# Row maxima of an mLSTM chunk: spread by TensorE, or through DRAM and a broadcasting load

## The edit

The three bf16 parts, the selection matrix and its four products go. SyncE stores the four rows of M to DRAM as soon as they stand, waits for that store, and issues two loads that broadcast them into EM on all 128 partitions. VectorE sets the mask after the rotary steps (`m_mask`), from EM in SBUF. The decays are rows of their own, turned by a small transpose, and VectorE adds them in pairs. Some semaphores are shared or renamed.

```diff
+        def spread_maxima(sp, n):
+
+            sp.wait_ge(E["rows_scan"], keep(sp, n + 1))
+            sp.dma_start(maxima_d[:, :], rM).then_inc(E["m_spread"], 16)
+            sp.wait_ge(E["m_spread"], keep(sp, 48 * n + 16))
+            for o in range(2):
+                sp.dma_start(EM[:, 2 * o:2 * o + 2, :], maxima_d.rearrange("(i o) t -> o i t", o=2)[o].partition_broadcast(P)
+                             ).then_inc(E["m_spread"], 16)
...
                 if more:
+                    spread_maxima(sp, n)
                     next_x(n, c, "p_ready", n)
                     turn_probs(sp)
...
                         sp.dma_start(w_out_sb[:, ks, :], A["w_out"][layer].rearrange("(k p) n -> p k n", p=P)[:, ks, :]
                                      ).then_inc(w_out_loaded[i], 16)
+                    spread_maxima(sp, n)
                     sp.wait_ge(E["p_ready"], n)
                     turn_probs(sp)
...
             def spread_rows(n):
                 pe.wait_ge(E["rows_ready"], n + 1)
-                for g in range(4):
-                    MM(T[1][:, g * P:(g + 1) * P], slot3[:, g, :], thirds[0:96, :], start=True, stop=True)
-                MM(T[0][:, P:P + 2], const4("parity"), dR, start=True, stop=True)
-                TR(T[0][:, 0:P], rowsP[:], ident).then_inc(E["tok_psum"], 1)
+                TR(T[0][:, 0:P], rowsP[:], ident)
+                TR(T[0][:, P:P + 4], decay_rows[:], ident[0:4, 0:4]).then_inc(E["tok_psum"], 1)
...
                 af(rE3, rmt, ACT.Exp, scale=-1.0)
                 cp(cA, rA)
-                cp(thirds[32:36, :], second[:])
...
                 rs_(V.tensor_tensor_scan(rM, rA, rA, mprev, ALU.max, ALU.max))
-                rs_(V.tensor_scalar(first_third, rM, -1.0, None, ALU.mult))
                 V.tensor_scalar(nML, rM[:, P - 1:P], -1.0, None, ALU.mult)
-                rs_(V.scalar_tensor_tensor(rest, rM, -1.0, first_third, ALU.mult, ALU.subtract))
-                V.tensor_tensor(rmt, rb, rM, ALU.add)
-                rs_(V.tensor_copy(second[:], rest))
-                rs_(V.tensor_tensor(last_third, rest, second[:], ALU.subtract))
-                V.memset(small_p[:, 114:115], 0.0).then_inc(E["rows_scan"], 1)
+                V.tensor_tensor(rmt, rb, rM, ALU.add).then_inc(E["rows_scan"], 1)
...
-                V.tensor_scalar(dR, const4("pair"), rE2[:, P - 1:P], None, ALU.mult).then_inc(E["rows_ready"], 1)
+                V.tensor_scalar(decay_rows[:], const4("parity"), rE2[:, P - 1:P], None, ALU.mult).then_inc(E["rows_ready"], 1)
...
-                V.tensor_copy(tok_p[:], T[0][:, 0:160].rearrange("p (q c) -> p q c", c=32)[:, :, 0:4])
-                V.tensor_tensor(EM, heads(T[1]), const("mask").unsqueeze(1).to_broadcast([P, 4, P]),
-                                ALU.add).then_inc(E["em_masked"], 1)
+                V.tensor_copy(tok_p[:], T[0][:, 0:160].rearrange("p (q c) -> p q c", c=32)[:, :, 0:4]
+                              ).then_inc(E["tok_read"], 1)
+
+            def m_mask(n):
+                dve.wait_ge(E["m_spread"], keep(dve, 48 * n + 48))
+                V.tensor_tensor(EM, const("mask").unsqueeze(1).to_broadcast([P, 4, P]), EM,
+                                ALU.subtract).then_inc(E["em_masked"], 1)
...
             def m_keys(n):
-                dve.wait_ge(E["em_masked"], n + 1)
+                dve.wait_ge(E["tok_read"], n + 1)
+                V.tensor_tensor(tdec, tdecays[:, 0::2], tdecays[:, 1::2], ALU.add)
...
                 tokens(n)
                 rope(n, NBLK * n + 4)
+                m_mask(n)
                 m_keys(n)
                 dve.wait_ge(E["rope_ready"], n + 1)
                 part_probs(n)
```

More of the change, by code:

```diff
@@ L85 @@
                      ("mask_s", 64), ("dmat_s", 256), ("inter_s", 4), ("tail_s", 4), ("full_s", 2),
-                     ("own", 8), ("own4", 4), ("one", 1), ("slot3", 256), ("past", 128), ("past_t", 32)])
+                     ("own", 8), ("own4", 4), ("one", 1), ("past", 128), ("past_t", 32)])
 C4, N4 = layout([("parity", 128), ("pair", 2), ("slot", 4), ("ones", 128), ("keep", 64), ("drop", 64),
@@ L128, in shape_constants @@
     put("one", np.ones(P))
[L129 to L133, removed]
     i = np.arange(P)
@@ L228, in build @@
         ps_d = nc.dram_tensor("ps_d", (TS, IN_COLS), F32, kind="Internal").ap()
+        maxima_d = nc.dram_tensor("maxima_d", (M_HEADS, CHUNK), F32, kind="Internal").ap()
         toep = nc.dram_tensor("toep", (A_HEADS, COPIES * TOEP), F32, kind="Internal")
@@ L279, in build @@
         rowsP = sb("rowsP", [P, P])
-        thirds = sb("thirds", [P, P], BF16)
-        second = sb("second", [4, P], BF16)
+        decay_rows = sb("decay_rows", [4, P])
         sm4 = sb("sm4", [4, 8])
@@ L369, in build @@
         ident_loaded, table_loaded = map(sem, ["ident_loaded", "table_loaded"])
-        toep_psum, toep_sb, toep_stored = map(sem, ["toep_psum", "toep_sb", "toep_stored"])
+        toep_made, toep_stored = map(sem, ["toep_made", "toep_stored"])
         def load_layer(eng, layer):
@@ L629, in build @@
                  "oT_psum", "oT_ready", "o_psum", "o_read", "mixa_ready", "proj_done", "proj_evac",
-                 "rows_psum", "rows_abs", "rows_ln", "rows_scan", "rows_exp", "rows_ready", "tok_psum", "em_masked",
+                 "rows_psum", "m_spread", "tok_read", "rows_abs", "rows_ln", "rows_scan", "rows_exp", "rows_ready", "tok_psum", "em_masked",
                  "em_ready", "mqk_psum", "mqk_ready", "mS_psum", "wM_ready", "m_inter_read", "kw_ready",
@@ L638, in build @@
         c_head = Chain("dve_head", 10, UNIT_STEPS)
-        c_rows = Chain("dve_rows", 9, UNIT_STEPS)
+        c_rows = Chain("dve_rows", 5, UNIT_STEPS)
         c_attn = Chain("dve_attn", 9, UNIT_STEPS)
@@ L675, in mix_count @@
             return 16 * (layer * MIX_TILES[mix_place(t)] + t // 3 + 1)
-        fgain_loaded = sem("fgain_loaded")
         c_tok = Chain("dve_tok", 2)
@@ L686, in build @@
         p_rows = mix_pair.rearrange("p (s h c) -> p s h c", s=2, h=A_HEADS)
-        tE2, tA, tE3, tE4, tdec = (tok_p[:, i, :] for i in range(5))
+        tE2, tA, tE3, tE4, tdecays = (tok_p[:, i, :] for i in range(5))
         sq = sc_xr2[:, 0:512]
@@ L700, in build @@
         rf, ri, rlf, rb = (EM[0:4, i, :] for i in range(4))
[L701 to L704, removed]
+        rab = rex
+        mprev, nML = sm4[:, 0:1], sm4[:, 1:2]
+        tdec = small_p[:, 120:122]
         def slot_banks(width):
@@ L762, in store_toeplitz @@
         def store_toeplitz(sp):
-            sp.wait_ge(toep_sb, 1)
+            sp.wait_ge(toep_made, 2)
             sp.dma_start(bass.AP(toep, 0, [[COPIES * TOEP, A_HEADS], [TOEP, COPIES], [1, TOEP]]),
@@ L846, in prompt_sp @@
                 keep_sample(p)
+                if p == (2 if layer else 3):
+                    spread_maxima(sp, N0)
                 if p == 3:
@@ L877, in unit @@
                         sp.dma_start(final_g, A["final_norm_gain"].unsqueeze(0).partition_broadcast(P)
-                                     ).then_inc(fgain_loaded, 16)
+                                     ).then_inc(gain_loaded, 16)
                     for i, b in enumerate(("mqk", "mvo")):
@@ L996, in start_pe @@
             pe.wait_ge(table_loaded, 32)
-            nc.tensor.matmul(B[0][0:A_HEADS, 0:TOEP], tab, oneh, start=True, stop=True).then_inc(toep_psum, 1)
+            nc.tensor.matmul(B[0][0:A_HEADS, 0:TOEP], tab, oneh, start=True, stop=True).then_inc(toep_made, 1)
         def prompt_transpose(pe, n):
@@ L1241, in prompt_pe @@
                     pe.wait_ge(E["proj_evac"], P0 + 7)
-                    pe.wait_ge(E["em_masked"], n + 1)
                     m_turn()
@@ L1246, in prompt_pe @@
             m_out(n)
-            pe.wait_ge(E["em_masked"], n + 1)
+            pe.wait_ge(E["tok_read"], n + 1)
             pe.wait_ge(E["mqk_ready"], n + 1)
@@ L1573, in prompt_act @@
                 block_sum(act, layer, 3)
-                act.wait_ge(toep_psum, 1)
-                cp(gt, B[0][0:A_HEADS, 0:TOEP]).then_inc(toep_sb, 1)
+                act.wait_ge(toep_made, 1)
+                cp(gt, B[0][0:A_HEADS, 0:TOEP]).then_inc(toep_made, 1)
                 block_hi(act, layer, 2)
@@ L1781, in start_dve @@
             V.memset(neg, MASKED)
-            V.memset(thirds[:], 0.0)
             V.memset(rowsP[:], 0.0).then_inc(E["cleared"], 1)
@@ L2400, in output_dve @@
             if last_layer:
-                dve.wait_ge(fgain_loaded, 16)
+                dve.wait_ge(gain_loaded, 16 * (DEPTH + 1))
             for at in range(2 * TILES):
```

## The computation

```python
def step(carry, xs):
    C, n, m = carry
    qc, kc, vc, ic, fc = xs
    b = jnp.cumsum(fc, axis=-1)
    d_log = jnp.where(causal, b[..., :, None] - b[..., None, :] + ic[..., None, :], -jnp.inf)
    g = b + m[..., None]
    m_t = jnp.maximum(g, jnp.max(d_log, axis=-1))
    w_intra = jnp.exp(d_log - m_t[..., None]) * jnp.einsum('bhtd,bhsd->bhts', qc, kc)
    w_inter = jnp.exp(g - m_t)
    ...
    m_new = m_t[..., -1]
    decay = jnp.exp(b[..., -1] + m - m_new)
    w_s = jnp.exp(b[..., -1:] - b + ic - m_new[..., None])
    C_new = decay[..., None, None] * C + jnp.einsum('bhs,bhsd,bhse->bhde', w_s, kc, vc)
```

## The kernel as it stood

| what | before |
| --- | --- |
| time, median of 3 runs | 1962.51 us (1961.45 to 1963.09) |
| the profiled execution | 1964.97 us, span 1963.2 us |
| TensorE busy | 1903.3 us, 97% of the span |
| VectorE, ScalarE, GpSimd busy | 85%, 46%, 15% |
| one steady chunk, 430.0 to 477.4 us | TensorE 47.40 of 47.40 us, VectorE 43.13, ScalarE 22.38 |
| granted TensorE clock in it | 1.00 |
| TensorE waiting for VectorE at the selection products | 1.9 us in all, 5 times |
| load of half the output weights, 2048 KB | x4, 8.0 us to landing |

### Its profile

One profiled execution on the slowest core, in us unless ns is written; L12 is line 12 of the kernel. 1 busy time (PEld: TensorE's weight loads), 2 busy tenths in 40 slices (PEclk: granted clock), 3 DMA queues, 4 the chain that ended last, 5 costly groups with the idle time before them and its releaser, 6 DMA issues.

```text
span 1963.2 us, 38591 instructions
## 1 busy us (share of the span) xinstructions
PE 1903.3 (97%) x13950; PEld 1055.3 (54%) x13950; DVE 1666.1 (85%) x4128; ACT 896.7 (46%) x2374; POOL 303.7 (15%) x288
## 2 busy tenths in 40 slices
PE   6999999999999999999999999999999999999998
PEld 3555555555555555444455555555555555554443
DVE  7898999989998999665478989998998999988776
ACT  7844445544445446232166454445444444562100
POOL 3011111111111121020011111111111111111100
PEclk9999999999999999999999999999999999999999
DMA  9222222222222225897642223222222222358652
GB/s 338 59 45 52 63 51 51 51 51 64 59 51 51 51 54 146 173 251 187 188 153 63 52 57 68 51 51 51 51 57 59 55 61 51 92 148 193 158 151 97
DMA packets 303431, 184.17 MB, mean 94 GB/s; under 512 B 267847, under 2 KB 277000, under 8 KB 303180
## 3 DMA queue, kind: packets, MB, share of 16 engines
q1 hardware_dynamic: 287348, 151.36, 32.0%
q0 software_dynamic: 7424, 29.43, 4.4%
q10 hardware_dynamic: 8568, 2.18, 0.5%
HBM read 85.24 MB, written 41.06 MB: 64 GB/s over the span
## 4 chain that ended last, share of the span: by engine, by line
PE 68%; DVE 19%; issue 6%; ACT 4%; DMA 2%; POOL 1%; DVEq 0%; POOLq 0%; SPq 0%; ACTq 0%
PE J L594 43%; PE J L1362 12%; PE W L1024 2%; DMA ST<-ST 1%; PE W L1110 1%; PE J L1085 1%; ACT W L578 1%; PE W L1141 1%; DVE W L2012 1%; DMA W<-in_w_in 1%; DVE sc_xr L1933 1%; DVE W L585 1%; DVE W L1932 1%; PE W L1154 1%; PE T L1132 1%
## 5 line engine op out<-in xcount | busy, mean ns | idle before, releaser
L594 PE MATMUL J<-W,uT_mix 128*128 128x512 f16 (+2 forms) x3072 | 608.2, 355 | 6.1 <-DVE W L585 4.8
L594 PE MATMUL J<-W,x_mix 128*128 128x512 f16 (+2 forms) x3072 | 603.9, 353 | 4.2 <-issue 2.8
L594 PEld LDWEIGHTS J<-W,uT_mix 128*128 128x128 f16 x3072 | 296.0, 99 | 276.7 <-issue 11.0
L594 PEld LDWEIGHTS J<-W,x_mix 128*128 128x128 f16 x3072 | 295.7, 98 | 271.0 <-issue 6.9
L1481 ACT ACTIVATE PB<-J,out_scale 128x512 f32<-128x512 f32 (+2 forms) x224 | 132.4, 591 | 245.5 <-PE J L594 237.0
L1362 PE MATMUL J<-W,EM_qkR_mix 128*128 128x512 f16 x480 | 115.3, 379 | 0.0
L1451 ACT ACTIVATE ST<-ST,small 128x1024 f16<-128x1024 f32 x32 | 36.8, 1149 | 150.7 <-DVE small L1984 150.7
L2478 POOL TENSOR_TENSOR ST<-HH,ge 128x512 f32<-128x512 f32 x32 | 41.4, 1293 | 403.6 <-DVE HH L1921 403.6
L2487 POOL TENSOR_TENSOR ST<-ST,ge 128x512 f32<-128x512 f32 x32 | 67.8, 2120 | 223.6 <-DVE ST L1968 223.6
L1445 ACT ACTIVATE sc_xr<-sc_xr,small 128x128 f32<-128x128 f32 x256 | 98.6, 386 | 0.0
L1362 PE MATMUL J<-W,x_mix 128*128 128x512 f16 x400 | 97.7, 383 | 0.0
(11 more groups left out here) (489 smaller groups left out, 3471.3 us busy)
## 6 DMA issues: line engine op xcount, KB each, us to landing
W<-in_w_in POOLq DMA_DIRECT2D x8, 2048.0 KB, 10.6
mix_d<-ST SPq DMA_DIRECT2D x32, 512.0 KB, 2.6
sc_xr<-in_x_prompt SPq DMA_DIRECT2D x20, 512.0 KB, 4.0
sc_xr<-x SPq DMA_DIRECT2D x20, 512.0 KB, 3.8
ST<-in_w_in POOLq DMA_DIRECT2D x4, 2048.0 KB, 12.1
W<-in_w_out SPq DMA_DIRECT2D x4, 2048.0 KB, 8.0
PB<-in_x_prompt SPq DMA_DIRECT2D x6, 512.0 KB, 4.3
x<-PB SPq DMA_DIRECT2D x6, 512.0 KB, 4.6
```

What stands on the lines that cost most here:

```text
L594: mm = nc.tensor.matmul(out, stationary(k, a), moving[:, k, b, :], start=(k == 0 and n == 0), stop=(k == KT - 1 and n == 2))
```

## On the chip

The edit cost 0.72% of the run time.

The changed kernel takes 1973.98 us (median of 5 runs, 1971.49 to 1977.12) against 1962.51 us (1956.49 to 1964.45): ratio on record 1.0072, 95% interval 1.0055 to 1.0089 (the quotient of the two medians is 1.0058). It is slower by 11.5 us; the two profiled spans, 1972.7 and 1963.2 us, differ by 9.5 us.

The account below looks back on a forecast made before the run. TensorE was taken to set the time, busy 47.40 of 47.40 us of a steady chunk. Less TensorE work (-15), fewer waits for the rows (-2) and last-chunk waiting (+5) gave -12 us: 1950 us, range 1944 to 1963 us.

Parts of the forecast that it names:

- TensorE does 0.48 us less in a chunk, 15 us in all: Between two projection blocks: selection and decay products go, one small transpose comes; 0.48 us a chunk, 15 us over 32 chunks.
- The waits of TensorE for the rows: TensorE's short waits for the rows, 1.9 us over the run, go because VectorE splits less and ScalarE drops a copy.
- The transpose goes out about 1 us later, and VectorE waits 1 to 2 us for it: On SyncE's queue: transpose of the probabilities issued about 1 us later, landing 5.5 us after that; VectorE waits 1 to 2 us.
- so I count nothing: At the mLSTM output: weights ready just before TensorE asks for them, so VectorE's wait was given no cost.
- The last chunk of a layer loses 2 to 3 us: In each layer's last chunk: round trip queues behind two 2 MB weight loads; 2 to 3 us of waiting, 5 us in all.
- The mask hardly waits: At VectorE's mask: maxima land near 445 on the profile clock, just before the rotary steps finish, so hardly any wait.
- The strongest other way: At attention values or mLSTM output: TensorE held 1.2 us every chunk, 0.7 us net loss, about 1984 us; chance of slower 0.12.
- the landing of the small table loads: In the maxima's round trip: the store was taken at about 2.3 us, as for the small table loads.

## Afterwards

### Why the prediction was wrong

The main cause of the measured loss is the round trip of the maxima through DRAM (a store, a wait for it, and two broadcasting loads on SyncE's queue), by way of the transpose of the probabilities. It delays that transpose on SyncE's in-order queue and slows it in flight, VectorE stands waiting for it in 31 of 32 chunks, and VectorE has no room for this: its chain runs from chunk to chunk nearly as long as TensorE's work. With the trip alone taken out, the changed kernel took 1947.68 us instead of 1973.98 us; with the trip alone added to the kernel before, in 28 of the 32 chunks, that took 2002.46 us instead of 1959.2 us, and each of these chunks 1.47 us more. A smaller part of the loss is TensorE's clock in the last chunk of each layer, which fell to 1.2 GHz for 6.8 us in each and made the same products take 3.1 us longer, of which the waits saved at the end of the chunk took back a part; what made it fall was not tested.

Point by point:

- *TensorE does 0.48 us less in a chunk, 15 us in all.* Right in size: 0.44 us between the two projection blocks, and 45.14 us a chunk instead of 45.59 us as soon as the trip was left out. (The window of 47.40 us that the prediction called one chunk is a little more than one.) The waits of TensorE for the rows, 1.9 us before, are gone as well. It is a gain only as long as VectorE's chain stays shorter than TensorE's work, and there it did not.
- *The transpose goes out about 1 us later, and VectorE waits 1 to 2 us for it.* Right in both numbers, in part by luck: 1.66 us behind the probabilities instead of 0.60 us, and 1.02 us of waiting in one steady chunk, 40.9 us in 31 times in all. The landing was taken as unchanged at 5.5 us, and it was 6.6 us. The transpose had landed some 0.76 us before VectorE came to read it (441.86 + 5.5 us against 448.12), and VectorE now takes 0.41 us longer from the probabilities to that read. By these rows, which are an estimate from one chunk, the later issue (1.06 us) or the slower flight (1.1 us) alone would just have been covered; it took both.
- *VectorE's wait costs TensorE nothing, as the weights of the mLSTM output are still ready just before TensorE asks for them ("so I count nothing").* This is the step that failed. The first reader on TensorE was looked at, and it does wait hardly at all (0.7 us in all). But VectorE does not win its lost microsecond back afterwards: it carries it through its in-order program to the retention weights, and there TensorE waits 18.2 us in 28 times (4.1 us in 3 before). From there the chunk's pace is VectorE's: 46.0 us on the mean of 14 chunks, where 45.8 us stood before and 45.2 us without the trip. In the same chunk VectorE's stretch from the start of the read of the probabilities to the end of the row scan became 1.24 us shorter (37.82 to 36.58 us), and the stretch from there to the next read 1.43 us longer (7.92 to 9.35 us), of which 1.02 us are the wait for the transpose and the rest, net, VectorE's own steps in their new order. What the dropped splitting had won, the wait and these steps took back with a little more; without the wait the two stretches would, by these figures, add up to 44.9 us, less than TensorE's 45.14 us.
- *The last chunk of a layer loses 2 to 3 us.* Right in kind, too small: 4.2 and 4.6 us. In layer 1 store and loads stood 4.94 us apart instead of 1.18 us, the transpose went out 4.8 us later, and TensorE waited 2.43 us for VectorE. What the sum had no term for is the clock: it was at 1.2 GHz for 6.8 us of each of these chunks and lengthened the same products by 3.1 us.
- *The mask hardly waits.* Right for the steady chunk: 3.7 us in 2 times over the run, 1.27 us of them in the last chunk of layer 1. With the trip moved to ScalarE's queue this turned round: VectorE waited 33.6 us for the maxima and only 4.5 us, once, for the transpose, at 1968.31 us.
- *The strongest other way: the later probabilities and mask hold TensorE at the attention values or the mLSTM output in every chunk, 1984 us.* The right mechanism at the wrong place: in the 28 steady chunks the hold came at the retention output, and 0.2 to 0.3 us a chunk were lost net, not 0.7 us.

How the delay of the transpose divides between its later issue and its slower flight was not measured by itself.

### What to carry to other kernels

An engine that is busy 85% of the span, as VectorE is here, can still be as tight as the one that is busy 97%: follow its in-order program around one whole iteration, and see whether a microsecond lost at one step is won back before the next iteration, not only whether the first reader behind it still has room. A small round trip through DRAM is cheap in bytes, but price what stands behind it in the queue and beside it in flight: here 256 KB of broadcast and a wait of 1.2 us delayed a transpose that was already the last to land. Where the gain of a change and its price lie on two engines, run it once without the price; that run says in one number what the idea is worth. And look at the granted clock of a stretch before its loss is put down to waiting alone: in the last chunks here the same products took 3.1 us more at the lower clock.

### What the runs showed of the hardware beyond this

The store of 2 KB to DRAM, with the wait for it, took 1.18 us from its issue to the issue of the loads behind it; the prediction had taken 2.3 us, the landing of the small table loads.

The rotary steps on VectorE change their duration with what GpSimd does beside them. Before, the first step overlapped a multiplication of GpSimd and took 1296 ns, and each of the two that follow 419 ns. After, the same steps came earlier against that multiplication:

```profile
441.99 0.68 DVE L2060 TENSOR_TENSOR ST<-PB,ropet 128x512 f32<-128x512 f32 x1
442.06 1.73 POOL L2485 TENSOR_TENSOR ge<-ge,PB 128x512 f32<-128x512 f32 x1 [7.17 <-DVE ge L1892]
442.59 2.02 DVE L2063 TENSOR_TENSOR ST<-PB,ropet 128x256 f32<-128x256 f32 x2
```

The first step now takes 0.68 us, the two others together 2.02 us, and GpSimd's multiplication 1.73 us instead of 1.28 us. On VectorE that is about 0.5 us more per chunk, which the wait for the transpose hid. The Trainium skill, page "Trainium Architecture — The Big Picture", section "What this means for kernel authors", says that within the engines' side of SBUF only VectorE and GpSimd contend, for a shared pair of ports under an exclusive lock; these durations agree that the two hinder each other, and do not show by which mechanism.
